# A two-layer mixture-of-experts trunk: the router's selection and the bf16 parts of its input rebuilt

## The edit

The scaled copy of `x`, the high part (rounded by ScalarE), the rest (by GpSimd), the middle part (ScalarE) and the lowest (GpSimd) replace the passes through PE and PSUM; token tile 0's are made before the router. The softmax's exponentials are taken for all four groups beside the choice of the group; the expert key becomes exp + bias * sum with a large negative number on the groups not chosen, and the two best are found with VectorE's eight-way maximum, ties by place (`tie`). Independent operations run between dependent ones (`step`, `after` instead of `link`). The second tile is squared in halves, turned and kept half by half, before its scale is known, in another order around the last adds; the memsets of the split buffers in layer 1 go to GpSimd. The diff, cut:

```diff
@@ -107,6 +108,7 @@
     c[:, C_HALF:C_HALF + 2] = i[:, None] // 16 % 2 == np.arange(2)[None, :]
+    c[:, C_TIE:C_TIE + E] = -np.arange(1, E + 1) / 64.0
     return c
...
@@ -226,16 +228,16 @@
+        yy = part(o, 1024)
+        o += 1024
         lowest = part(o, 1024)
         scales = part(3456, 2 * P).rearrange("p (a n) -> p a n", a=TT)
+        tie = con[:, C_TIE:C_TIE + E]
         grow = part(18432, P)
         gq = part(18400, 4 * KD).rearrange("p (i k) -> p i k", i=4)
-        BACK = ((4, 3), (6, 7))
-        yy = part(o, 1024)
-        o += 1024
         lg = part(o, 72).rearrange("p (a n) -> p a n", a=TT)
...
@@ -504,9 +516,10 @@
                     if slot == SPLIT:
-                        sp.wait_ge(h_back, 4)
+                        sp.wait_ge(logits_done, 1)
                     if slot == SPLIT1:
                         sp.wait_ge(x_free, 2)
+                        sp.wait_ge(left_ready, 8)
                     return
...
@@ -588,6 +601,29 @@
+            def subtract_high(l, tt, g):
+                pool.wait_ge(high_ready, 4 * l + 2 * tt + g + 1)
+                pool.tensor_tensor(left[:, g], left[:, g], parts[0][:, tt, 4 * g:4 * g + 4, :], ALU.subtract).then_inc(left_ready, 1)
+            def lowest_part(l, tt, g):
+                pool.wait_ge(middle_ready, 4 * l + 2 * tt + g + 1)
+                pool.tensor_tensor(parts[2][:, tt, 4 * g:4 * g + 4, :], left[:, g], parts[1][:, tt, 4 * g:4 * g + 4, :],
+                                   ALU.subtract).then_inc(part_ready, 1)
+            for l in range(2):
+                for tt in range(TT):
+                    subtract_high(l, tt, 0)
+                    subtract_high(l, tt, 1)
+                    lowest_part(l, tt, 0)
+                    lowest_part(l, tt, 1)
+            pool.wait_ge(part_ready, 8)
+            pool.memset(part(Y_HI, 1024), 0.0)
+            for half in range(2):
+                pool.memset(yy[:, 512 * half:512 * half + 256], 0.0)
+            pool.memset(swT, 0.0).then_inc(split_ready, 2)
...
@@ -650,12 +686,35 @@
+            def square_half(l, g):
+                act.wait_ge(mixed, 4 * l + 3 + g)
+                act.activation(yy[:, 0:512] if g else lowest[:, 512:1024], x[:, 1, 512 * g:512 * g + 512], ACT.Square,
+                               accum_out=small[:, 24:25] if g == 0 else small[:, 9:10]).then_inc(squares if g else half_squares, 1)
+            def high_part(l, tt, g):
+                act.wait_ge(normed, 2 * l + 3 + tt)
+                if tt or l:
+                    act.wait_ge(part_ready, 4 * l + 2 * tt - 1 + g)
+                act.activation(left[:, g], columns_of(tt, g), ACT.Copy, scale=small[:, 14 + tt:15 + tt]).then_inc(scaled, 1)
+                act.wait_ge(scaled, 4 * l + 2 * tt + g + 1)
+                act.copy(parts[0][:, tt, 4 * g:4 * g + 4, :], left[:, g]).then_inc(high_ready, 1)
+            def middle_part(l, tt, g):
+                act.wait_ge(left_ready, 4 * l + 2 * tt + g + 1)
+                act.copy(parts[1][:, tt, 4 * g:4 * g + 4, :], left[:, g]).then_inc(middle_ready, 1)
             def keep_tile(i, tt):
                     act.wait_ge(s_router, 160)
-                act.wait_ge(hT_psum, TURNED[i] + tt)
+                if i == 2:
+                    act.wait_ge(hT_psum, TURNED[i] + tt)
+                else:
+                    act.wait_ge(raw_turned, 4 * (i // 2) + 2 * tt + 1)
                 for k in range(4):
...
@@ -866,38 +925,30 @@
             root_tile(1, 0)
+            high_part(0, 0, 0)
+            high_part(0, 0, 1)
+            middle_part(0, 0, 0)
+            middle_part(0, 0, 1)
             gates(2)
             keep_tile(1, 0)
+            keep_tile(1, 1)
             gates(3)
             act.activation(small[:, 40:41], con[:, C_TURN:C_TURN + 1], ACT.Sqrt)
-            square_tile(1, 4)
+            square_half(0, 0)
+            square_half(0, 1)
             root_tile(1, 1)
-            keep_tile(1, 1)
                 act.activation(small[:, 40:41], small[:, 41:42], ACT.Exp)
-                banks = [(tt, b) for tt in range(TT) for b in range(2)]
-                def keep_part(i, done, counter, n):
-                    tt, b = banks[n]
-                    act.wait_ge(done, 4 * l + n + 1)
-                    act.copy(parts[i][:, tt, :, 64 * b:64 * b + 64],
-                             ps[:, BACK[tt][b], :].rearrange("p (k q) -> p k q", k=KD)).then_inc(counter, 1)
-                keep_part(0, h_back, p0_ready, 0)
+                high_part(l, 1, 0)
                 act.wait_ge(gate_sub, 2 * l + 1)
+                act.activation(rt[:, 64:128], rt[:, 64:128], ACT.Exp).then_inc(gate_exp, 1)
+                high_part(l, 1, 1)
+                act.wait_ge(gate_sub, 2 * l + 2)
                 act.activation(rt[:, 8:16], rt[:, 8:16], ACT.Exp).then_inc(gate_exp, 1)
-                keep_part(0, h_back, p0_ready, 1)
-                keep_part(0, h_back, p0_ready, 2)
-                act.wait_ge(gate_sub, 2 * l + 2)
-                act.activation(rt[:, 128:144], rt[:, 128:144], ACT.Exp).then_inc(gate_exp, 1)
-                keep_part(0, h_back, p0_ready, 3)
-                for n in range(4):
-                    keep_part(1, r1_done, p1_ready, n)
-                for n in range(4):
-                    keep_part(2, r2_done, part_ready, n)
+                middle_part(l, 1, 0)
+                middle_part(l, 1, 1)
...
@@ -1042,13 +1094,18 @@
             root_o(4)
-            keep_oT(4)
             square_tile(0, 6)
             root_tile(3, 0)
+            keep_oT(4)
+            high_part(1, 0, 0)
+            high_part(1, 0, 1)
             keep_oT(5)
-            square_tile(1, 8)
+            middle_part(1, 0, 0)
+            middle_part(1, 0, 1)
+            keep_tile(3, 1)
+            square_half(1, 0)
+            square_half(1, 1)
             root_tile(3, 1)
-            keep_tile(3, 1)
             total = moe(1)
...
@@ -1062,6 +1119,16 @@
                 dve.wait_ge(dstep, count[0])
+            def step(ins):
+                count[0] += 1
+                ins.then_inc(dstep, 1)
+                return count[0]
+            def after(n):
+                dve.wait_ge(dstep, n)
...
@@ -1095,14 +1162,27 @@
                 link(dve.reciprocal(small[:, 14 + tt:15 + tt], small[:, 12 + tt:13 + tt]))
-                scale_tile(tt)
+                dve.sem_inc(normed, 1)
+            def half_var_tile(l):
+                dve.wait_ge(half_squares, l + 1)
+                link(TS(small[:, 25:26], small[:, 24:25], 1.0 / D, EPS, ALU.mult, ALU.add))
+            def second_var_tile(l):
+                dve.wait_ge(squares, 4 * l + 4)
+                STT(small[:, 11:12], small[:, 9:10], 1.0 / D, small[:, 25:26], ALU.mult, ALU.add).then_inc(var_ready, 1)
                     dve.wait_ge(s_router, 160)
-                dve.wait_ge(hT_psum, TURNED[i] + tt)
+                if i == 2:
+                    dve.wait_ge(hT_psum, TURNED[i] + tt)
+                else:
+                    dve.wait_ge(raw_turned, 4 * (i // 2) + 2 * tt + 2)
                 TTo(hT[:, 4:8, tt * P:(tt + 1) * P], ps[:, TURN_AT[i][tt] + 1, :].rearrange("p (k t) -> p k t", k=4),
...
@@ -1323,27 +1403,23 @@
             dve.wait_ge(s_gains, 48)
-            for tt in range(TT):
-                gated(2 * tt)
-                if tt == 1:
-                    keep_tile(1, 0)
-                gated(2 * tt + 1)
-                var_tile(1, tt)
-                norm_tile(1, tt)
+            gated(0)
+            gated(1)
+            var_tile(1, 0)
+            norm_tile(1, 0)
+            gated(2)
+            keep_tile(1, 0)
+            gated(3)
+            half_var_tile(0)
             keep_tile(1, 1)
-            def first_best(dst, v, n, best, tmp, least):
-                link(RED(best, v, AX.X, ALU.max))
-                link(TTo(tmp, v, spread(best, 2, n), ALU.is_equal))
-                link(STT(tmp, tmp, -16.0, spread(con[:, C_SLOT:C_SLOT + n], 1, TT), ALU.mult, ALU.add))
-                link(RED(least, tmp, AX.X, ALU.min))
-                link(TTo(dst, tmp, spread(least, 2, n), ALU.is_equal))
+            second_var_tile(0)
+            norm_tile(1, 1)
                 r48 = lambda off: rt[:, off:off + 64].rearrange("p (a g e) -> p a g e", a=TT, g=NG)
+                ge = lambda v: v.rearrange("p a (g e) -> p a g e", g=NG)
                 base = 0 if l == 0 else dve.value_load(cum[0][0:1, 2 * NQ:2 * NQ + 1], min_val=1, max_val=MOST)
...
@@ -1351,34 +1427,55 @@
                 gl, el = lg[:, :, 0:NG], lg[:, :, NG:].rearrange("p a (g e) -> p a g e", g=NG)
-                link(RED(c2(0), gl, AX.X, ALU.max))
-                TTo(r(8, 4), gl, spread(c2(0), 2, NG), ALU.subtract).then_inc(gate_sub, 1)
-                link(TTo(r(16, 4), gl, spread(rb[:, l, 0:NG], 1, TT), ALU.add))
-                first_best(r(24, 4), r(16, 4), NG, c2(2), r(32, 4), c2(4))
-                goh = r(24, 4)
-                gb = spread(goh, 3, NE)
```

(195 more changed lines are left out.)

## The program it belongs to

```python
def rms_norm(x, g):
    y = x * lax.rsqrt(jnp.mean(x * x, axis=-1, keepdims=True) + EPS)
    return y * g

def hier_moe(h, w_rg, b_rg, w_re, b_re, w_gate, w_up, w_down):
    t = h.reshape(-1, d)                                   # 256 x 1024
    gl = t @ w_rg                                          # 4 groups
    gp = jax.nn.softmax(gl, axis=-1)
    g_sel = jnp.argmax(gl + b_rg, axis=-1)
    g_onehot = jax.nn.one_hot(g_sel, 4)
    g_w = jnp.sum(gp * g_onehot, axis=-1)
    el = jnp.einsum('td,dge->tge', t, w_re)                # 8 experts in each group
    el_sel = jnp.sum(el * g_onehot[:, :, None], axis=1)
    ep = jax.nn.softmax(el_sel, axis=-1)
    bias_sel = g_onehot @ b_re
    _, e_idx = lax.top_k(ep + bias_sel, 2)
    e_w = jnp.take_along_axis(ep, e_idx, axis=-1)
    e_w = e_w / jnp.sum(e_w, axis=-1, keepdims=True)
    within = jnp.sum(jax.nn.one_hot(e_idx, 8) * e_w[..., None], axis=1)
    combine = g_onehot[:, :, None] * within[:, None, :] * g_w[:, None, None]
    out = jnp.zeros_like(t)
    for g in range(4):
        gate = jnp.einsum('td,edf->tef', t, w_gate[g])     # expert width 256
        up = jnp.einsum('td,edf->tef', t, w_up[g])
        hid = jax.nn.silu(gate) * up * combine[:, g, :, None]
        out = out + jnp.einsum('tef,efd->td', hid, w_down[g])
    return out

for i in range(2):
    x = x + mixer_i(rms_norm(x, norm_mix_g[i]))
    x = x + hier_moe(rms_norm(x, norm_ffn_g[i]), ...)
return rms_norm(x, final_norm_g)
```

## Baseline

| | |
|---|---|
| time, median of 3 | 778.56 us (776.97 to 779.63) |
| span of the profiled execution | 776.3 us |
| PE / VectorE / ScalarE / GpSimd busy | 685.0 / 292.1 / 249.3 / 35.1 us |
| DMA | 238.45 MB, 307 GB/s over the span |
| 152.1 to 160.5 us (router, layer 0) | PE busy 8.20 of 8.40 us, granted clock 1.00, DMA 394 GB/s |
| 160.5 to 164.0 us | DMA 246 GB/s |
| 164.0 to 171.2 us (first gate and up) | PE busy 7.17 of 7.20 us, granted clock 1.00, DMA 101 GB/s |
| 518.8 to 527.6 us (router, layer 1) | PE busy 8.14 of 8.80 us, granted clock 1.00, DMA 429 GB/s |
| 527.6 to 531.7 / 531.7 to 538.8 us | DMA 320 / 222 GB/s |
| 538.8 to 552.0 us | PE busy 13.20 of 13.20 us, DMA 425 GB/s |

### Profiler output for the unedited kernel

How to read it: one execution, slowest core, us unless ns; L and a number is a source line. 1 busy time by engine, 2 the same in 40 slices (tenths; PEclk the granted TensorE clock), 3 DMA queues, 4 the chain that set the end, 5 groups by cost and what they waited for, 6 DMA issues and landing times.

```text
span 776.3 us, 16139 instructions
## 1 busy us (share of the span) xinstructions
PE 685.0 (88%) x6390; PEld 401.0 (52%) x6390; DVE 292.1 (38%) x767; ACT 249.3 (32%) x583; POOL 35.1 (5%) x36
## 2 busy tenths in 40 slices
PE   7899999999868768567999999899999999984996
PEld 5798454565424424334444544556655656652563
DVE  6898822261101001011321635644433433331334
ACT  6588614441101101011302333442323322321224
POOL 2580000000000000000000000000000000000000
PEclk9999999999989788898999999999999999997999
DMA  8546549969999999999990673068999933999981
GB/s 231 165 149 242 131 154 422 363 257 422 419 422 419 421 419 422 420 421 403 380 342 0 243 284 124 1 242 328 423 418 423 420 132 134 424 418 421 420 351 55
DMA packets 64191, 238.45 MB, mean 307 GB/s; under 512 B 21744, under 2 KB 23936, under 8 KB 39552
## 3 DMA queue, kind: packets, MB, share of 16 engines
q1 hardware_dynamic: 63232, 237.36, 77.3%
q10 hardware_dynamic: 896, 0.22, 0.1%
HBM read 235.47 MB, written 2.10 MB: 306 GB/s over the span
## 4 chain that ended last, share of the span: by engine, by line
PE 57%; SPq 17%; DMA 12%; DVE 6%; ACT 5%; issue 2%; DVEq 0%; ACTq 0%
SPq L447 14%; PE ps L1981 12%; PE ps L2074 10%; PE ps L1889 6%; PE ps L2036 6%; PE ps L1961 5%; DMA ring<-in_moe_w_up 4%; PE ps L2001 4%; DMA hT<-in_moe_w_up 4%; DMA ring<-in_moe_w_down 3%; SPq L445 3%; PE ps L1742 2%; PE ps L2137 2%; PE ps L2148 2%; ACT work L778 2%
## 5 line engine op out<-in xcount | busy, mean ns | idle before, releaser
L1981 PE MATMUL ps<-ring,work 128*32 128x256 f32 x1504 | 126.1, 415 | 34.2 <-DMA ring<-in_moe_w_gate 12.8
L1981 PEld LDWEIGHTS ps<-ring,work 128*32 128x32 f32 x1504 | 71.2, 119 | 75.1 <-issue 54.3
L1981 PE MATMUL ps<-work 128*32 128x256 f32 x864 | 90.2, 405 | 22.1 <-DMA ring<-in_moe_w_up 7.6
L1479 DVE TENSOR_TENSOR work<-ps,work 128x256 f32<-128x256 f32 x21 | 12.9, 613 | 190.8 <-PE ps L1981 190.8
L1981 PEld LDWEIGHTS ps<-work 128*32 128x32 f32 x864 | 49.9, 117 | 52.0 <-issue 35.5
L2036 PE MATMUL ps<-ring,work 128*32 128x512 f32 x464 | 70.7, 611 | 5.4 <-issue 4.8
L1961 PE MATMUL ps<-work,xr 128*128 128x128 bf16 x736 | 66.4, 219 | 0.7 <-DVE work L1388 0.6
L1961 PE MATMUL ps<-work 128*128 128x128 bf16 x368 | 63.9, 219 | 0.0
L1961 PEld LDWEIGHTS ps<-work,xr 128*128 128x128 bf16 x736 | 57.6, 98 | 8.9 <-issue 3.3
L1889 PE MATMUL ps<-ring,work 128*128 128x512 f32 x128 | 57.0, 597 | 1.6 <-ACT work L839 1.1
L2074 PE MATMUL ps<-ring,hT 128*128 128x512 f32 x128 | 56.7, 595 | 0.4 <-ACT hT L660 0.4
(11 more groups left out here) (344 smaller groups left out, 1052.1 us busy)
## 6 DMA issues: line engine op xcount, KB each, us to landing
ring<-in_moe_w_down SPq DMA_DIRECT2D x22, 2048.0 KB, 24.2
ring<-in_moe_w_gate SPq DMA_DIRECT2D x21, 2048.0 KB, 19.6
ring<-in_moe_w_up SPq DMA_DIRECT2D x16, 2048.0 KB, 29.7
work<-in_moe_w_up SPq DMA_DIRECT2D x12, 2048.0 KB, 20.0
work<-in_moe_w_gate SPq DMA_DIRECT2D x9, 2048.0 KB, 29.0
work<-in_moe_w_down SPq DMA_DIRECT2D x8, 2048.0 KB, 23.1
ring<-in_ssm_w_glu SPq DMA_DIRECT2D x4, 2048.0 KB, 9.5
ring<-in_attn_w_qkv SPq DMA_DIRECT2D x4, 2048.0 KB, 26.9
```

Of the source, the lines that this page charges most:

```text
L1981: ins = mm(ps[s, 6 + j // 2, 0:256], xg[:, k, s], pairs[slots[e // 2]][e % 2][:, k, :], start=(k == 0), stop=(k == KD - 1))
```

## Timing with the edit

The kernel needs nearly the same time, 0.2% more.

| | before | after |
|---|---|---|
| time, median of 22 runs each | 779.47 us (776.84 to 781.05) | 780.65 us (777.90 to 783.80) |
| ratio after / before | | 1.002, 95% interval 1.0012 to 1.0029 |
| span of the profiled execution | 776.3 us | 778.0 us |
| PE / VectorE / ScalarE / GpSimd busy | 685.0 / 292.1 / 249.3 / 35.1 us | 680.4 / 292.9 / 254.8 / 55.0 us |

The change makes the kernel 0.2% slower, about 1.2 us; 6.8 us less had been forecast.

A forecast was written before the change was run, and what follows sets the result against it. The router was taken to gate both expert phases, layer 0's later held by DMA, layer 1's mostly by PE. Savings of 4.0 and 2.8 us, about 6.8 in all, gave 771.8 us, range 768.5 to 776.5.

The forecast's parts named there:

- Layer 1's products had been forecast 6.8 us earlier: Both routers: savings of 4.0 us in layer 0 and 2.8 in layer 1, about 6.8 us together.
- What the router saves moves the experts' phases, and the loads take back hardly any of it: Start of both expert phases: the router's saving moves each whole phase forward; the load queue takes hardly any back.
- The logits come 2.1 us earlier in layer 0 and 0.6 in layer 1: Second token tile before the router: logits and scale come about 2.1 us earlier in layer 0, 0.6 in layer 1.
- The choice takes 4.8 us: VectorE, logits to mask: about twenty steps and one wait for ScalarE's exponentials, 4.8 us, 2.1 less per layer.
- feared for the wrong one: Router, milder way to end slower: GpSimd slows beside VectorE and the lowest part holds the gather; no size given.
- The subtractions taken from PE were off the critical path: PE in the router: some 4 us of subtraction matmuls go, off the critical path once the mask was late.
- its parts were ready by 157.83 us, as estimated: Layer 0's parts: three GpSimd subtractions at 1.27 us after the last high part near 154, lowest ready near 157.8.
- The strongest way to end slower, PE idle and the clock fallen: First 7.11 us of products double in both layers: 14.2 us lost against 6.8, so 786; chance of slower overall 0.04.

## Looking back

### Why the prediction was wrong

The forecast was 771.8 us, 6.8 less; measured was 0.2% more (780.65 against 779.47 us).

**Main cause.** The parts' subtractions were put on GpSimd in the same microseconds in which VectorE chooses the experts, and off PE, which then had nothing to do. The first held VectorE, the second let TensorE's clock fall. In layer 0 choosing takes 8.44 us instead of the 4.11 that the same operations take with GpSimd idle and the exponentials not late, and from mask to first products it is 6.60 us instead of 4.07 with PE kept busy. Layer 1's products had been forecast 6.8 us earlier and came 1.96 later; of these 8.8 us the two choices, 8.44 and 7.89 us instead of the estimated 4.8, make up 6.7. With GpSimd writing zeros instead of subtracting for the second token tile, which leaves its middle and lowest parts out, the kernel took 771.70 us (ratio 0.9902, 0.9882 to 0.9923); with the full work and five filler matmuls in each router it took 776.64 us (0.997, 0.995 to 0.9989).

**What the router saves moves the experts' phases, and the loads take back hardly any of it: held, but for large savings.** In layer 0 the first products began 1.14 us later than before, in layer 1 1.96 us, and the trace ends 1.7 us later. From layer 1's first products to the end it is 244.3 us after and 244.6 before. It is 244.5 with the fillers, where these products started 4.15 us earlier. With the memsets, where they started 9.64 us earlier, it is 246.4: 2.1 us were taken back, and PE waited 1.5 us more for weights there.

**The logits come 2.1 us earlier in layer 0 and 0.6 in layer 1: held, with more in layer 1.** It is 2.08 us in layer 0. In layer 1 they follow the last add after 4.34 us instead of 5.90, 1.56 less, but that add itself is delayed 0.62, nearly all by four transposes (0.58 us) put between the output projection's matmuls: a net gain of 0.94.

**The choice takes 4.8 us: the step that failed.** It takes 8.44 and 7.89 us. The number of steps was well counted: unhindered, put alone into the kernel before, they take 4.11 us. Missing were the subtractions' effect on VectorE, some 3.5 us in layer 0 (0.93, 2.14 and 1.35 us for rows that otherwise take 0.16, 0.41 and 0.41), and 0.85 us of waiting for the exponentials, which ScalarE puts behind a scaled copy of 1.21 us and a rounding of 0.62; of the latter the estimate had a part. The forecast saw GpSimd and VectorE side by side and feared for the wrong one: GpSimd kept to 1.15 us a subtraction, VectorE stood. The proof that it is GpSimd's reading: four useless subtractions on GpSimd in the old kernel lengthen its choice from 6.87 to 9.39 us and the time by 0.32% (ratio 1.0032, 1.002 to 1.0044), while memsets in the new one leave the two-tensor operations at their normal length (the pairs at 0.41 us). The Trainium skill's page "SBUF — State Buffer", section "Who interferes with whom", says that a VectorE instruction with two SBUF inputs contends with a GpSimd instruction that reads SBUF and not with one that only writes, and that reductions never do. This trace agrees on each point. The same section says that `tensor_scalar` can also contend; the pair that ends the choice took 0.81 us instead of 0.38 beside the memsets in layer 0, but 0.38 beside memsets in layer 1, and in the changed kernel 0.71 in layer 1, where the memsets of the split buffers now run on GpSimd. So a memset can hold it, and doesn't always.

**The subtractions taken from PE were off the critical path: wrong twice.** First, in the kernel before they were as critical as the mask: with nothing but the new choice put into the kernel before, the mask was ready 2.8 us sooner and the time stayed (ratio 1.0001, 0.9982 to 1.0021), since the last rounding of the parts came at 159.04 us and the gather at 159.09. The parts had to go another way for anything to be won, which the change does, and its parts were ready by 157.83 us, as estimated (in part by luck: the three subtractions began 0.46 us later and took 0.44 less than estimated). Second, with the passes that write the normed rows and the residuals they kept PE busy, 8.20 of 8.40 us, through the router. With the residuals alone left, PE works 0.28 of 4.90 us before the mask, and the granted clock is 0.50 in the next 1.9 us and 0.62 in the gather. The Trainium skill's page "TensorE: Matmul & The Clock Gate", section "What's actually happening", has the slow level as the idle state, which activity lifts; the trace agrees for the pause of 5.95 us in layer 0. But with the fillers the clock also fell once with hardly a pause (0.19 us), in layer 1.

**The strongest way to end slower, PE idle and the clock fallen: it happened, at another place and smaller.** The price was set at double time for the first 7.11 us of products, 14.2 us in both layers. Those products ran at clock 1.00 in 7.04 us. It was the last residual (1.89 us instead of 0.95) and the gather (4.33 instead of 2.84) that met the slow clock, 2.5 us in layer 0, as the fillers show. The stretch from mask to first products is only 1.65 us longer than before because a wait of 0.67 us between gather and products is gone (in layer 1 one of 1.19), for which the forecast had no term and which no run tried alone. The fallen clock should have been a term of the sum with the price of the work that comes right behind the pause, not a tail.

**The two costs feed each other.** A held VectorE brings the mask later, so PE's pause is longer. With the memsets the pause in layer 0 was some 3 us instead of 5.95, and the clock never fell there; in layer 1 it fell all the same, after a pause of 1.68 us (0.60 in the gather). So the two can be told apart by layer 0's rows alone.

Not tried: another order on ScalarE with the exponentials ahead of the copies, and subtractions that GpSimd would make outside VectorE's choice with all the parts kept.

### What to carry to other kernels

Before work is moved from PE to GpSimd because that engine is idle, look at what VectorE does in those microseconds: a chain of tiny operations with two inputs in SBUF can lose most of the length of each GpSimd read, however small they are (here 0.6 to 0.9 us on average for each subtraction). Count PE's side work in a waiting stage as what may hold its clock, and price the first matmuls behind a new pause at the slow level. And when a chain is shortened, ask which second chain ends within tenths of a microsecond of it: the gain stops there.

### What the runs showed of the hardware

- A GpSimd subtraction of 128x512 f32 (1.15 us) delays VectorE operations of 128x8 to 128x32 with two SBUF inputs till it ends. Between two such subtractions VectorE often got through with one operation only: two successive pairs on 128x32, 0.41 us each when free, took 2.14 and 1.35 us, across the ends of three of them. One-input operations (TENSOR_REDUCE, MAX8) went on at 0.15 to 0.3 us.
- GpSimd itself lost little: 1.15 us each, and 5.37 us for four in the old kernel, 1.34 each with their waits.
- The clock: a pause of 5.95 us of PE in layer 0 was followed by 0.50; one of about 3 us in the same place, with the memsets, by 1.00. In layer 1 with the memsets a pause of 1.68 us was followed by 1.00 for 1.1 us and then by 0.60 in the gather. With the fillers, in layer 1, the clock was 0.50 from 517.0 to 519.0 us although PE had been busy since 510 but for 0.19 us, last with 26 matmuls of 128x36. So the length of the last pause alone doesn't tell whether the clock falls; what does, the runs leave open.
- ScalarE's scaled copy of 128x512 f32 took 1.21 us where it reads `x` at a stride of eight elements, and its rounding of as many elements that lie together 0.62. The Trainium skill's page "SBUF — State Buffer", section "Door 1: The DMA port swizzle", says that a stride costs nothing up to four f32 elements and slows the reads beyond; the rows agree. A scaled copy of as many elements that lie together in PSUM took 0.69 us in the same trace, so the scale alone doesn't make the 1.21; the stride was not tried alone.
